# Last head group of attention 2: two modulation loads issued between its moves, and VectorE's modulation units one slot later

### Which function is being tuned?

```python
mod = silu(c) @ w_ada + b_ada
sh1, sc1, gt1, sh2, sc2, gt2 = split(mod, 6)
h = rmsnorm(x, g_pre_mix) * (1.0 + sc1) + sh1
proj = h @ w_in                                   # q, k, v of both attentions, index heads, ga, gb
ya = attention_moba(rope(qa), rope(ka), va) @ w_moba_out
yb = attention_dsa(rope(qb), rope(kb), vb, q_idx, k_idx, w_idx) @ w_dsa_out
y = (sigmoid(ga) * ya + sigmoid(gb) * yb) @ w_o
x = x + gt1 * rmsnorm(y, g_post_mix)
h = rmsnorm(x, g_pre_ffn) * (1.0 + sc2) + sh2
x = x + gt2 * rmsnorm(square(relu(h @ w_ff1)) @ w_ff2, g_post_ffn)
```

### Which lines change?

GpSimd issues load 4 after the first eight of the last group's 16 moves and load 5 after twelve, where both stood behind all 16. On VectorE, units 4 to 7 of this stretch move from slots 0, 2, 4 and 6 of the turn `TURN_GATE + 1` to slots 1, 3, 5 and 7; within a slot a unit comes behind whatever else the slot holds.

```diff
-            def move_heads(g):
+            def move_heads(g, js=range(QUADS)):
                 pool.wait_ge(p2_normed, g + 1)
                 if g:
                     pool.wait_ge(p2_t_ready, g * 4)
-                for j in range(QUADS):
+                for j in js:
                     for i in range(QUADS):
                         move_p(pool, j, i)
...
             for n in range(4):
                 load_shift(n)
-            move_heads(3)
-            for n in (4, 5):
-                load_shift(n)
+            move_heads(3, (0, 1))
+            load_shift(4)
+            move_heads(3, (2,))
+            load_shift(5)
+            move_heads(3, (3,))
             pool.wait_ge(p2_moved, 4 * MOVES)
             load_gain(1, g_post_mix)
             for n in (6, 7):
                 load_shift(n)
             for q in range(CHUNKS):
                 rest_of_sum(SUMS_GATE[0] + q, gate_quarter(q))
...
             for s in range(UPT):
                 split(TURN_GATE + 1, s + AHEAD)
                 if s == 1:
                     turn_p(3)
                 if s == 3:
                     attn2_low(3)
                 if s >= 4:
                     gate_gain(0, s - 4, SCORES + s - 4)
-                if s % 2 == 0:
+                if s % 2:
                     ada(96, 4 + s // 2, acc_b, 2 + s // 4)
```

### Where does the old version spend its time?

One profiled execution on the slowest core, in us unless ns is written; L12 is line 12 of the kernel. 1 busy time (PEld: TensorE's weight loads), 2 busy tenths in 40 slices (PEclk: granted clock), 3 DMA queues, 4 the chain that ended last, 5 costly groups with the idle time before them and its releaser, 6 DMA issues.

```text
span 1772.9 us, 24981 instructions
## 1 busy us (share of the span) xinstructions
PE 1756.7 (99%) x8130; PEld 1442.1 (81%) x8130; DVE 1264.7 (71%) x1649; ACT 880.6 (50%) x1227; POOL 203.7 (11%) x377
## 2 busy tenths in 40 slices
PE   9999999999999999999999999999999999999998
PEld 7777778887888888788888888888888888888886
DVE  5677779777988787777678868777775654455455
ACT  6766675545445354444445455444444544444443
POOL 1011101010233332400010101000000000000000
PEclk9999999999999999999999999999999999999999
DMA  9778778555788898798998957999998765555554
GB/s 362 251 259 286 235 277 310 208 159 189 228 277 286 268 304 267 252 310 298 326 307 287 324 180 257 323 313 314 308 297 241 238 215 193 192 194 193 191 194 138
DMA packets 201710, 454.29 MB, mean 256 GB/s; under 512 B 20160, under 2 KB 31408, under 8 KB 201264
## 3 DMA queue, kind: packets, MB, share of 16 engines
q1 hardware_dynamic: 168080, 343.28, 59.6%
q0 software_dynamic: 33424, 110.19, 18.6%
q10 hardware_dynamic: 144, 0.03, 0.0%
HBM read 434.03 MB, written 12.06 MB: 252 GB/s over the span
## 4 chain that ended last, share of the span: by engine, by line
PE 89%; DMA 4%; DVE 4%; ACT 1%; issue 1%; POOL 0%; SPq 0%; DVEq 0%; ACTq 0%
PE bank L1660 28%; PE bank L1662 28%; PE bank L1661 28%; DMA ada_raw<-in_w_ada 2%; DMA raw<-in_w_in_a 2%; DVE w_lo L1054 1%; PE bank L1830 1%; DVE acc_a L1061 1%; PE bank L1706 1%; PE bank L1813 1%; DMA rope_ab<-rot 0%; POOL sums_r L388 0%; PE bank L1925 0%; PE bank L1805 0%; PE bank L1802 0%
## 5 line engine op out<-in xcount | busy, mean ns | idle before, releaser
L1054 DVE TENSOR_TENSOR w_lo<-raw,w_hi 128x1024 fp32r<-128x1024 f32 x605 | 729.0, 1211 | 406.9 <-ACT w_hi L647 405.6
L647 ACT ACTIVATE w_hi<-raw 128x1024 fp32r<-128x1024 f32 x605 | 633.5, 1050 | 742.0 <-PE bank L1662 616.1
L1660 PE MATMUL bank<-w_hi,h_hi 128*128 128x512 f32 x2272 | 893.0, 393 | 2.3 <-DVE w_lo L1164 1.2
L1662 PE MATMUL bank<-w_hi,h_lo 128*128 128x512 f32 x2272 | 884.8, 389 | 0.0
L1661 PE MATMUL bank<-w_lo,h_hi 128*128 128x512 f32 x2272 | 884.5, 389 | 0.0
L1660 PEld LDWEIGHTS bank<-w_hi,h_hi 128*128 128x128 f32 x2272 | 426.6, 188 | 95.2 <-issue 7.1
L1662 PEld LDWEIGHTS bank<-w_hi,h_lo 128*128 128x128 f32 x2272 | 426.5, 188 | 89.9
L1661 PEld LDWEIGHTS bank<-w_lo,h_hi 128*128 128x128 f32 x2272 | 426.8, 188 | 85.7
L534 POOL DMA_DIRECT2D ada_raw<-in_w_ada x160 | 85.5, 535 | 764.0 <-DVE acc_a L1061 514.8
L1061 DVE SCALAR_TENSOR_TENSOR acc_a<-ada_raw,cond,acc_a 128x1024 f32<-128x1024 f32 x112 | 143.2, 1279 | 17.8 <-DMA ada_raw<-in_w_ada 17.7
L1061 DVE SCALAR_TENSOR_TENSOR acc_b<-ada_raw,cond,acc_b 128x1024 f32<-128x1024 f32 x48 | 61.4, 1279 | 7.4 <-DMA ada_raw<-in_w_ada 7.2
(11 more groups left out here) (210 smaller groups left out, 936.9 us busy)
## 6 DMA issues: line engine op xcount, KB each, us to landing
raw<-in_w_ff SPq DMA_DIRECT2D x256, 512.0 KB, 4.6
raw<-in_w_in SPq DMA_DIRECT2D x176, 512.0 KB, 4.9
ada_raw<-in_w_ada POOLq DMA_DIRECT2D x160, 512.0 KB, 5.7
raw<-in_w_in_a SPq DMA_DIRECT2D x69, 512.0 KB, 5.0
ada_more<-in_w_ada POOLq DMA_DIRECT2D x32, 512.0 KB, 5.9
raw<-in_w_out_a SPq DMA_DIRECT2D x32, 512.0 KB, 5.3
raw<-in_w_o SPq DMA_DIRECT2D x32, 512.0 KB, 5.2
raw<-in_w_moba SPq DMA_DIRECT2D x16, 512.0 KB, 5.6
```

The source lines that it names most:

```text
L647: act.activation(used(w_hi, turn, s), used(raw, turn, s), ACT.Copy).then_inc(hi_ready, 1)
L1054: dve.tensor_tensor(used(w_lo, turn, s), used(raw, turn, s), used(w_hi, turn, s).bitcast(F32), ALU.subtract).then_inc(lo_ready, 1)
L1660: pe.matmul(out_ap, hi, rhs_hi, start=start, stop=False)
L1662: return pe.matmul(out_ap, lo, rhs_hi, start=False, stop=stop)
```

### How long did it take before?

| what | before |
|---|---|
| time, median of 3 runs (lowest to highest) | 1777.22 us (1774.96 to 1778.72) |
| the profiled execution's own time, and its span | 1774.61 us, 1772.9 us |
| TensorE (PE) matmuls busy, share of the span | 1756.7 us, 99% |
| VectorE (DVE) busy | 1264.7 us, 71% |
| GpSimd (POOL) busy | 203.7 us, 11% |
| PE busy from 725 to 737 us, of 12.00 us | 9.77 us |
| PE busy in each of 701 to 713, 713 to 725, 737 to 749 us | 12.00 us |
| one split on DVE (L1054), mean of 605 | 1211 ns |
| one modulation unit on DVE (L1061), mean | 1279 ns |
| granted TensorE clock | 0.999 |

### What happened to the run time?

Change in run time: +0.17%.

| | before | after |
|---|---|---|
| time, median of 12 runs each (lowest to highest) | 1776.93 us (1774.01 to 1779.79) | 1779.89 us (1778.3 to 1781.69) |
| ratio to before, 95% interval | | 1.0017 [1.001, 1.0025] |
| the profiled execution's own time, and its span | 1774.61 us, 1772.9 us | 1779.8 us, 1778.1 us |
| VectorE (DVE) starts the transposes of the turned weights | 727.33 us | 728.17 us |
| TensorE waits in front of the products with them | 2.23 us | 3.21 us |

A forecast was written before the change was run, and what follows sets the result against it. The prediction took TensorE to bound the kernel: 2 us won before the products with the turned weights and 3 us lost at the gate quarter, about +1 us, gave 1778.2 us, range 1775.2 to 1781.2.

The forecast's parts named there:

- the wait of 2.23 us in front of the products with the turned weights comes from unit 4: TensorE waits 2.23 us for VectorE's transposes, which stand behind unit 4 though the moves had all landed by 724.11.
- the moves land at 725 to 726 with the loads between them: GpSimd issues the moves about 1.1 us later; they land at 725 to 726 and VectorE's transposes end at 727 to 728.
- a start of TensorE 1.3 to 2.2 us earlier: At the products with the turned weights, TensorE starts 1.3 to 2.2 us earlier because the transposes wait for the moves alone.
- The case named as the strongest way to slower: Last four moves land near 728, transposes end at 730, the gate's rest near 738.5; about 1781 us; slower had chance 0.11.
- the win is given back at the gate quarter: Unit 5 ends near 733.5, load 7 issues at 733.7, gate's rest is done near 735.7; TensorE waits some 3 us.

### Why was the prediction right on the time and wrong on the moves?

The forecast was 1778.2 us, within 0.2% of before; the kernel took 1779.89 us, ratio 1.0017 [1.001, 1.0025]. The side and the range held. The sum was about +1 us, 2 us won and 3 us lost; the measured change was about +3 us, some 4.5 us won and 7.5 us lost. Both sides of the sum were too small by more than a factor of two, and that their difference stayed within the range, 3 us to either side, is in part luck.

**Main cause of the measured outcome.** The change took modulation unit 4, an accumulation on VectorE that waited for its load, out of the way of the transposes behind it, which is worth some 4.5 us, and gave back more than that at two places. With unit 4 alone moved behind the transposes the kernel took 1772.95 us, against 1777.47 before on the same chip. With the loads issued between the moves added to that it took 1776.09 us: they make the last moves land late, and the transposes start at 728.40 instead of 725.15 us. With units 5 to 7 in the later slots added instead it took 1776.29 us: the low part of the first gate quarter comes late and TensorE waits 1.83 us for it. The whole change has both and took 1779.89 us, against 1776.93 before in its own comparison.

**That the wait of 2.23 us in front of the products with the turned weights comes from unit 4, and not from the moves: right.** With unit 4 alone moved, the transposes started at 725.15 and the wait was gone.

**That the moves land at 725 to 726 with the loads between them: wrong; this is the term that was mis-sized.** The estimate has the later issue (1.1 us) and little of the loads' transfer in it. The transposes, which waited for the moves alone, started at 728.17 with the whole change, and at 727.42 and 728.40 in two more kernels with the loads there. The last move took 7.98 us from issue to landing; before, the moves issued from 718 to 721 us had a median of 4.2. 1 MB of loads ran ahead of the last moves while the weight loads went on: the first packet of the last four moves started at 724.06 us, when 237 of the 256 packets of the two loads had started, where before it started at 720.31, ahead of all of them. A weight load issued in the same 3 us took 9.8 us, and 8.1 and 9.3 us in the two other kernels with the loads there; with the loads behind the moves it took 4.9, 6.9 and 7.4 us. So instead of a start of TensorE 1.3 to 2.2 us earlier, its wait grew from 2.23 to 3.21 us. The case named as the strongest way to slower, moves near 728 and the gate's low part done near 738.5, is what happened (728.2 and 739.27); its time of 1781 was 1.1 us too long.

**That the win is given back at the gate quarter, because unit 5 moves behind the low parts of the attention output, load 7 waits for unit 5 and the gate's low part stands behind load 7: right, chain and times.** Forecast for transposes ending at 727.2: unit 5 done near 733.5, load 7 at 733.7, the low part done near 735.7. With only VectorE's slots changed the transposes ended at 727.34, unit 5 at 733.67, load 7 went out at 733.96 and the low part was done at 735.87. The wait was 1.83 us there and not 3, because TensorE started the products with the turned weights at 728.33 and not at 727.1. In the whole change it was 1.59, because TensorE itself came late.

**Left out: the clock.** A wait cost more than its length where the clock fell behind it. With the whole change the granted clock was 0.50 from 731.40 to 734.60 us and the products with the turned weights took 4.34 us instead of 2.88, some 1.5 us more. With VectorE's slots alone it was 0.51 from 738 to 740 us, behind the wait at the gate.

**What stays open.** Unit 4's place was worth 4.5 us by the medians (1777.47 less 1772.95), twice the 2.23 us of the wait that it removed. The two profiled executions are 2.07 us apart (1774.61 and 1772.54), about that wait; but the one of before lies 2.3 us under the median of its kernel (1776.93), and what the other runs of before lose beyond it stands in no profile. A fall of the clock behind the removed wait is one candidate, and the mean clock of the timed runs does not show it: 23 of 30 runs of before had 0.998 or less, against 2 of 8 with unit 4 alone moved, but the profiled execution of the latter also has 0.998, with a clock of 1.00 up to 1757 us, and the runs with 0.999 are still 3.4 us apart (medians 1776.61 and 1773.22). It also stays open how much of the moves' delay comes from the loads ahead of them by themselves, and how much from the weight stream that slowed these loads.

### What carries over to other kernels?

Before a large prefetch is issued ahead of small transfers that the critical path waits for, price the small ones as landing behind it, not only as issued behind its issue: here two issues of 0.57 us made the moves land about 4 us later. When a unit of background work is moved to a later slot, follow what its completion releases through every engine's program: here an accumulation on VectorE released a load on GpSimd, behind whose issue stood a subtraction that TensorE needed. Move only the unit that is in the way.

### What did the runs show of the hardware that was not expected?

A small transfer stood behind large ones that were issued before it on the same queue: the 64 packets of the last four moves started at 724.06 us, when 237 of the 256 packets of two 512 KB loads had started.

The length of a single wait did not tell whether TensorE's clock fell behind it. In the profiled executions it fell to half (0.50 and 0.51) after waits of 3.21 us (whole change) and 1.83 us (VectorE's slots alone), and stayed at 1.00 after waits of 2.73, 2.23 and 1.47 us. The Trainium skill, TensorE: Matmul & The Clock Gate, part 1, says that the clock is set by how busy TensorE has been recently; these five waits agree in so far as both falls came after a standstill, but what set them apart from the other three is not shown here.
